# Hawk/HGRN2 block on eight cores: the second tile's norm from its fp32 columns, the other tiles' row factors through DRAM, and a store tile for each weight piece

## Chip, cores and metric

One Trainium2 chip, all 8 cores. The time is device microseconds (us) of the slowest core. Each core works on 2 of the 16 sequences and runs the same program; nothing is exchanged between cores, but they share the chip's memory.

## What is computed

For each sequence (2048 rows of 1024 columns), in bfloat16 matmuls with fp32 sums:

```
h = rms_norm(x, norm_g);  z = h @ w_in            # 8192 columns: xa ga q f i gb gm(a|b)
xa = causal 4-tap conv(xa);  ya = rg_lru(xa) * silu(ga);   out_a = ya @ proj_a
f = lb + (1-lb)*sigmoid(f);  o = hgrn2_chunked(silu(q), 1-f, i, log f)   # 8 heads, chunks of 64
yb = rms_norm(o, g) * silu(gb);                            out_b = yb @ proj_b
x = x + (sigmoid(gma + b)*out_a + sigmoid(gmb + b)*out_b) @ w_out
y = rms_norm(x, final_norm_g)
```

`rms_norm` scales each row of x by 1/sqrt(mean(x*x) + eps): this factor of a row is called its row factor below.

## The kernel before

**Tiles, chunks, groups.** A core's 4096 rows are cut into 8 tiles of 512 (t = 0 to 7). Activations lie feature-major: 128 features on the partitions, 512 rows along the free axis. One tile is 88 *groups* of 8 matmuls each (128x128 weights, 512 moving columns): 8 groups each for xa, q, f, ga, gb, gma, gmb, pa, pb, i and wo. A tile is walked in 4 chunks (c = 4t + ph), and each chunk takes two of the 8 heads (a head is called a unit n). The function `dense_order` writes the order of all 704 groups; `slots(c)` gives each of a chunk's groups a slot k from 0 to 21 (12 slots for the first part, 10 for the second). In tile 0 the eight gma and eight gmb groups are spread four to a chunk over c = 0 to 3.

**Five programs.** Each engine has its own program, which walks the same slots: at each slot it does the group (matmul, or eviction from PSUM), and then what is listed for that slot by hand. The programs are in order; they meet in semaphores. Between the dense groups TensorE (PE) does the small matmuls of the two recurrences: `gates`, `turn_k`, `scores`, `values`, `outputs`, `turn`. VectorE (DVE) does the convolution, the scans, the masks and `norm_o`; ScalarE (ACT) the exponentials and most evictions; GpSimd (POOL) the reciprocal roots, small copies, and the issue of all transfers that convert fp32 to bf16; SyncE (SP) issues the others.

**Weights.** There are 88 weight pieces of 128x1024. `wpk` in DRAM holds them in fp32. 15 are kept in SBUF (`KEPT_PARTS`: i 0 to 3, wo 0 to 7 and q0, f0, q1 alone), each loaded 16 groups before its first use. The other 73 go through a ring of 14 slots and are loaded again for every tile. `STORE` names for each piece a tile: up to it and in it the piece comes from fp32 `wpk` by POOL's queue (line 1460), and in it SP writes it as bf16 to the scratch tensor `wbf` (line 1645); in later tiles SP loads it from `wbf` (line 1640). A load waits until the group that used its slot is done, and, where that one was stored, until the store has landed (lines 1457 and 1638). `STORE` runs through the 16 numbers of `PLAN`, 0 to 4.

**Norm of the input.** Tile 0: fp32 columns of x (`xt`) are loaded into XF, which lies in the memory of GA and GB; the squares are summed by matmuls with ones into a PSUM bank, so that the row factors stand on all partitions (RB), and `HT[0]` gets x*g*RB. Tiles 1 to 7: `columns(t, i)` loads x transposed and converted (POOL's queue, line 1465); SP loads the same rows in row order, ACT takes sums of squares (`row_sums`, line 718), POOL the roots (`roots_x`). The 512 factors then stand one to a partition and must come to all partitions: DVE multiplies the identity with them (`scale_rows`, DG, line 1138), PE multiplies ones with DG in fp32 (line 494, into PS4), ACT copies PS4 to RB (line 723). Then `norm_x(t, k)`, k = 0 to 7 (line 1146), scales HT in place; for tile 1 this is done in c = 2 and 3.

**The end.** Tile 7's last rows are normed by DVE, ACT and SP after the last wo group (`rows`, `last_sums`, `last_root`, `last_scale`, and a multiply of DVE at line 1448).

## Time and profile before

| | |
|---|---|
| median of 3 runs | 1409.87 us (1407.03 to 1410.57) |
| the profiled execution's own time | 1410.83 us |
| span of its slowest core (4) | 1409.3 us |
| spans of the others | 1390.4 to 1407.2 us |
| PE, DVE, ACT, POOL busy (core 4) | 96%, 75%, 65%, 26% |
| DMA | 237 MB moved by core 4 |

The span runs from the first to the last instruction of a core. A busy PE need not be PE at its peak: the matmuls overlap, and so their rate is read from the distance of starts. In a timeline the columns are start, duration, engine, line, operation, output<-input, and in brackets how long the engine had stood idle before and what released it. In a table of windows they are the window, its length, busy us (and number of instructions) of PE, PEld, DVE, ACT and POOL, the granted TensorE clock as a share of full speed, the mean busy share of 16 DMA engines (overlaps can bring it above 1), and GB/s.

### The profile page before, as it was taken

Reading aid. Unit: us, or ns where it says so; the run is one execution under the profiler, and the core shown is the slowest. Engines: PE = TensorE matmul, PEld = TensorE weight load, DVE = VectorE, ACT = ScalarE, POOL = GpSimd, SP = SyncE. Lnnn points to the kernel's source line nnn. Section 1 sums busy time; section 2 is a strip of 40 time slices with the busy share of each in tenths; the row PEclk is TensorE's granted clock in tenths of the full one; section 3 lists DMA queues with packets and bytes.
Section 4 is the critical chain, followed back from the end, with each engine's and each line's share of the span. In section 5 each row is a group of like instructions: output and inputs, shape, how many; then the busy total and the mean of one; then the engine's idle time right before and its main releaser. Section 6 shows DMA issues by size and latency. Waiting matters only on the chain.

```text
span 1409.3 us, 29940 instructions; the slowest of 8 cores (1390.4 to 1409.3 us)
## 1 busy us (share of the span) xinstructions
PE 1354.9 (96%) x7330; PEld 658.0 (47%) x7330; DVE 1053.4 (75%) x1927; ACT 918.5 (65%) x1679; POOL 366.0 (26%) x757
## 2 busy tenths in 40 slices
PE   6899999899999999989999999999999999999996
PEld 2344444444454444444444444454444544444442
DVE  5578888677788776787767887678787787777655
ACT  4677776666676766666765666766666766667732
POOL 4144345332333323223222121121102111101110
PEclk9999999999999999999999999999999999999998
DMA  9997989997999879997799657764367643445351
GB/s 189 181 159 119 181 137 183 175 183 155 192 183 175 188 149 210 183 200 178 185 216 246 153 145 217 202 187 136 110 186 177 187 136 106 143 157 166 99 194 60
DMA packets 115798, 237.03 MB, mean 168 GB/s; under 512 B 12976, under 2 KB 13104, under 8 KB 115632
## 3 DMA queue, kind: packets, MB, share of 16 engines
q0 software_dynamic: 46368, 84.43, 40.8%
q1 hardware_dynamic: 69120, 150.42, 34.1%
q8 instruction: 67, 1.10, 0.3%
...
## 4 chain that ended last, share of the span: by engine, by line
PE 81%; DMA 9%; issue 3%; DVE 3%; POOL 2%; ACT 2%; DVEq 0%; ACTq 0%; SPq 0%; POOLq 0%
PE PS L414 60%; PE PS L409 7%; PE PS L412 7%; DMA WR<-wpk 4%; DMA wbf<-WF 2%; PE PS L432 2%; DMA WF<-wpk 1%; PE PS L486 1%; PE PS L475 1%; PE PS L442 1%; PE PS L472 1%; PE PS L454 1%; PE PS L463 1%; POOL WF L1460 1%; POOL WR L1460 0%
## 5 line engine op out<-in xcount | busy, mean ns | idle before, releaser
L414 PE MATMUL PS<-HT,WF 128*128 128x512 bf16 x3392 | 782.3, 380 | 2.6 <-DMA WF<-wpk 2.6
L414 PEld LDWEIGHTS PS<-HT,WF 128*128 128x128 bf16 x3392 | 325.7, 98 | 362.2 <-issue 8.8
L1460 POOL DMA_DIRECT2D WF<-wpk x277 | 154.4, 564 | 372.1 <-PE PS L414 256.2
L684 ACT ACTIVATE KTT<-PS 128x512 bf16<-128x512 bf16 x64 | 38.2, 596 | 189.3 <-PE PS L442 189.3
L1021 DVE SCALAR_TENSOR_TENSOR XC<-XA,PAR,XC 128x512 f32<-128x512 f32 x192 | 135.8, 748 | 0.2 <-DVE MSK L1196 0.2
L1502 POOL TENSOR_SCALAR SMALL<-SMALL 128x4 f32<-128x4 f32 (+1 forms) x101 | 26.3, 261 | 416.3 <-DVE SMALL L1120 322.4
L1120 DVE TENSOR_REDUCE SMALL<-JNK 128x4 f32<-128x512 f32 x64 | 43.8, 684 | 109.8 <-ACT JNK L711 109.8
L412 PE MATMUL PS<-WR,GB 128*128 128x512 bf16 x512 | 114.5, 382 | 8.6 <-DMA WR<-wpk 4.6
L414 PE MATMUL PS<-SG,WF 128*128 128x512 bf16 x512 | 113.1, 379 | 0.0
L414 PE MATMUL PS<-SGB,WF 128*128 128x512 bf16 x512 | 112.9, 379 | 0.0
L1504 POOL TENSOR_TENSOR SMALL<-SMALL,NHALF 128x4 f32<-128x4 f32 (+1 forms) x101 | 98.1, 971 | 15.0
L1057 DVE TENSOR_TENSOR_SCAN BB<-KEEP,BB 128x512 f32<-128x512 bf16 x64 | 78.2, 1225 | 28.5 <-ACT BB L641 28.5
L1091 DVE TENSOR_TENSOR ATT<-PS,MSK 128x512 bf16<-128x512 f32 x64 | 44.1, 690 | 69.5 <-PE PS L454 69.5
L635 ACT ACTIVATE AA<-PS,DP 128x512 f32<-128x512 f32 x64 | 44.0, 687 | 64.1 <-PE PS L432 64.1
L412 PEld LDWEIGHTS PS<-WR,GB 128*128 128x128 bf16 x512 | 49.5, 98 | 68.1 <-issue 12.3
L414 PEld LDWEIGHTS PS<-SGB,WF 128*128 128x128 bf16 x512 | 49.4, 98 | 57.3 <-issue 0.4
L414 PEld LDWEIGHTS PS<-SG,WF 128*128 128x128 bf16 x512 | 49.4, 98 | 56.6
L699 ACT ACTIVATE SBF<-ST,G 128x128 bf16<-128x128 f32 x192 | 68.9, 392 | 2.7 <-DVE ST L1113 2.2
L630 ACT ACTIVATE GI<-PS,DP 128x512 f32<-128x512 f32 x64 | 43.9, 685 | 40.8 <-PE PS L432 40.8
L409 PE MATMUL PS<-WR,HT 128*128 128x512 bf16 x256 | 58.2, 387 | 4.3 <-DMA WR<-wpk 4.3
L1045 DVE TENSOR_TENSOR_SCAN MM<-AA,HST,XC 128x512 f32<-128x512 f32 x48 | 61.4, 1279 | 0.0
L606 ACT ACTIVATE SG<-PS 128x512 bf16<-128x512 f32 x64 | 38.2, 596 | 34.8 <-PE PS L414 34.8
(137 smaller groups left out, 2240.2 us busy)
## 6 DMA issues: line engine op xcount, KB each, us to landing
WF<-wbf SPq DMA_DIRECT2D x307, 256.0 KB, 3.6
WF<-wpk POOLq DMA_DIRECT2D x277, 256.0 KB, 9.7
...
wbf<-WF SPq DMA_DIRECT2D x73, 256.0 KB, 7.6
...
HT<-xt POOLq DMA_DIRECT2D x28, 256.0 KB, 8.6
WR<-wpk POOLq DMA_DIRECT2D x15, 256.0 KB, 23.7
...
```

Source lines behind the costliest of these rows:

```text
L409: ins = pe.matmul(ps[:, :], HT[t % 2][:, k, j * 128:(j + 1) * 128], W[k // 2][:, (k % 2) * 512:(k % 2 + 1) * 512], start=k == 0, stop=k == 7)
L412: ins = pe.matmul(ps[:, :], GB[:, k, j * 128:(j + 1) * 128], W[k // 2][:, (k % 2) * 512:(k % 2 + 1) * 512], start=k == 0, stop=k == 7)
L414: ins = pe.matmul(ps[:, :], W[0][:, k * 128:(k + 1) * 128], src, start=k == 0, stop=k == 7)
L630: act.activation(GI[:, :], PS[4][:, :], AF.Tanh, bias=dp(72 + n % 8), scale=0.5).then_inc(s.gi, 1)
L635: act.activation(AA[n % 2][:, :], PS[4][:, :], AF.Tanh, bias=dp(80 + n % 8), scale=0.5).then_inc(s.aa, 1)
L699: act.activation(SBF[n % 2][:, i, :], cur, AF.Copy, scale=G3[:, m, i:i + 1]).then_inc(s.sbf[n % 2], 1)
L1021: dve.scalar_tensor_tensor(C[:, :], X[:, k:k + TT], par(P_CW + 8 * k + m), C[:, :], ALU.mult, ALU.add).then_inc(s.conv[n % 2], 1)
L1045: dve.tensor_tensor_scan(MM[n % 2][:, :], AA[n % 2][:, :], XC[n % 2][:, :], h0, ALU.mult, ALU.add).then_inc(s.h, 1)
L1057: dve.tensor_tensor_scan(BB[n % 2][:, :], KEEP[:, :], BB[n % 2][:, :], 0.0, ALU.mult, ALU.add).then_inc(s.bs, 1)
L1091: dve.tensor_tensor(ATT[n % 2][:, :, :], PS[5][:, :].rearrange("p (h t) -> p h t", h=4), MSK[:, :].unsqueeze(1).to_broadcast([128, 4, 128] ...
L1460: pool.dma_start(out=W[:, :], in_=dram["wpk"][p["k"]]).then_inc(sem, 16)
L1504: pool.tensor_tensor(S, S, NHALF[:, 0:w], ALU.pow).then_inc(two, 1)
```

## The change

1. **Norm of tile 1 from fp32 columns.** Its columns go into XF as tile 0's did (`x_next`, four transfers of 512 KB on SP's queue, from c = -1 on), ACT squares them (`squares_next`), DVE adds them up (`squares_sum`), PE multiplies with ones (`ones_next`, two fp32 matmuls of 512 columns), ACT makes RB (`norm_next`), and `norm_x(1, k)` reads XF, in c = 1. Its four row blocks, its four `columns` and its row factors by matmul go. Since XF lies in GA and GB, the gma groups of tile 0 move to c = 2 and its gmb groups to c = 3.
2. **Row factors of tiles 2 to 7 through DRAM.** DG, IDF, PE's and ACT's `scale_rows` go. SP writes the 128x4 factors to a scratch tensor (`rstd_out`, c = 4t+2, k = 0), and after that has landed reads them back as one row of 512 to all partitions (`rstd_in`, k = 6). `norm_x(t+1, 0)` waits for that; it stands at k = 11 instead of 5, and the other seven at k = 12, 17, 20 and in the next chunk at 0, 6, 6, 7.
3. **16 kept pieces.** xa5, f0, xa1 and f6 are kept in the place of q0, f0, q1; `KEPT_LEAD` says how many groups ahead each part is loaded.
4. **A store tile for each piece** (`STORED_IN`; 9 is never, such a piece always comes from fp32).
5. The slots of nearly all other operations on all engines are set anew, those of the last tile too. For c = 4 and up the order of the dense groups is unchanged.

```diff
-KEPT_PARTS = [[PIDX["i", g] for g in range(4)], [PIDX["wo", g] for g in range(4)], [PIDX["wo", g] for g in range(4, 8)],
-              [PIDX["q", 0]], [PIDX["f", 0]], [PIDX["q", 1]]]
+KEPT_ALONE = (("xa", 5), ("f", 0), ("xa", 1), ("f", 6))
+KEPT_PARTS = [[PIDX["i", g] for g in range(4)], [PIDX["wo", g] for g in range(4)], [PIDX["wo", g] for g in range(4, 8)]]
+KEPT_PARTS += [[PIDX[ne]] for ne in KEPT_ALONE]
+KEPT_LEAD = (38, 74, 16, 18, 50, 80, 12)
-PLAN = (3, 3, 0, 4, 2, 4, 3, 1, 4, 2, 3, 4, 3, 4, 2, 3)
-STORE = {k: PLAN[n % len(PLAN)] for n, k in enumerate(k for k in range(NP) if k not in KEPT)}
+STORED_IN = {
+    "xa": (2, 9, 9, 1, 0, 3, 4, 0),
+    "q": (5, 5, 0, 0, 3, 3, 9, 5),
+    "f": (2, 9, 1, 0, 0, 3, 0, 3),
+    "ga": (0, 4, 9, 2, 2, 2, 3, 1),
+    "gb": (3, 4, 2, 0, 3, 3, 4, 5),
+    "gma": (0, 0, 4, 4, 2, 4, 2, 3),
+    "gmb": (9, 5, 1, 1, 4, 3, 2, 3),
+    "pa": (4, 2, 4, 2, 1, 3, 9, 3),
+    "pb": (5, 5, 4, 4, 1, 3, 2, 2),
+    "i": (1, 9, 0, 0, 3, 0, 1, 2),
...
+}
...
-        if 0 <= c < 4:
-            s += first[4 * c:4 * c + 4]
+        if c in (2, 3):
+            s += first[8 * (c - 2):8 * (c - 2) + 4]
...
+        if c in (2, 3):
+            n += first[8 * (c - 2) + 4:8 * (c - 2) + 8]
...
-            def scale_rows(t, j):
-                pe.wait_ge(s.dg, 4 * (t - 1) + j + 1)
...
-                pe.matmul(PS[4][:, CS[j]], ONF[:, :], DG[j][:, :], start=True, stop=True).then_inc(s.rbm, 1)
+            def ones_next(h):
+                pe.wait_ge(s.sxn, 3 * h + 3)
+                pe.matmul(PS[7][:, :], ONF[:, :], XR[2 * h][:, 0:TT], start=h == 0, stop=h == 1).then_inc(s.ones, 1)
...
+            def squares_next(g):
+                act.wait_ge(s.xf[g], 32)
+                if g == 3:
+                    act.wait_ge(s.sxn, 3)
+                act.activation(XR[(0, 1, 2, 1)[g]][:, :], XF[g][:, :], AF.Square).then_inc(s.sx, 1)
+
+            def norm_next():
+                act.wait_ge(s.ones, 7)
+                act.wait_ge(s.ht, 8)
+                act.wait_ge(s.evd, EVD["xa", 0, RAW - 1])
+                act.activation(RB[:, :], PS[7][:, :], AF.Ln, bias=EPSC[:, 0:1], scale=1.0 / D).then_inc(s.sxa, 1)
+                act.wait_ge(s.sxa, 2)
+                act.activation(RB[:, :], RB[:, :], AF.Exp, scale=-0.5).then_inc(s.rb, 1)
...
+            def squares_sum(g):
+                X = XR[(0, 1, 2, 1)[g]]
+                dve.wait_ge(s.sx, 5 + g)
+                dve.tensor_tensor(X[:, 0:TT], X[:, 0:TT], X[:, TT:D], ALU.add).then_inc(s.sxn, 1)
+                if g % 2:
+                    Y = XR[g - 1]
+                    dve.wait_ge(s.sxn, 3 * (g // 2) + 2)
+                    dve.tensor_tensor(Y[:, 0:TT], Y[:, 0:TT], X[:, 0:TT], ALU.add).then_inc(s.sxn, 1)
...
             def norm_x(t, k):
                 H = HT[t % 2]
+                if t == 1:
+                    dve.wait_ge(s.rb, 2)
+                    dve.wait_ge(s.dense, RAW)
+                    dve.scalar_tensor_tensor(H[:, k, :], XF[k // 2][:, (k % 2) * TT:(k % 2 + 1) * TT], par(P_NG + k), RB[:, :], ALU.mult, ALU.mult).then_inc(s.ht, 1)
+                    return
                 if k == 0:
-                    dve.wait_ge(s.rb, t + 1)
+                    dve.wait_ge(s.rsi, 16 * (t - 1))
...
+            def rstd_out(t):
+                sp.wait_ge(s.rx, t - 1)
+                sp.dma_start(out=dram["rstd"][t], in_=SMALL[:, 0:4]).then_inc(s.rso, 16)
+
+            def rstd_in(t):
+                sp.wait_ge(s.rso, 16 * (t - 1))
+                sp.wait_ge(s.ht, 8 * t)
+                rows = dram["rstd"][t].rearrange("p j -> (p j)").unsqueeze(0).to_broadcast([128, TT])
+                sp.dma_start(out=RB[:, :], in_=rows).then_inc(s.rsi, 16)
+
+            def x_next(g):
+                sp.wait_ge(s.ht, 2 * g + 2)
+                sp.dma_start(out=XF[g].rearrange("p (c t) -> p c t", c=2), in_=dram["xt"][1, :, 2 * g:2 * g + 2, :]).then_inc(s.xf[g], 16)
...
-        _at = _p["first"] - 16
+        _at = _p["first"] - KEPT_LEAD[PART_OF[_p["k"]]]
```

## Rows read from the trace of the kernel before

**Rows 1.** Cores: span and mean granted TensorE clock.
```profile
core 4: 1409.3 us, clock 0.991
core 5: 1393.9 us, clock 0.995
```

**Rows 2.** Page: DMA queues (packets, MB, share), then issues (count, KB, us to landing).
```profile
q0 software_dynamic: 46368, 84.43, 40.8%
q1 hardware_dynamic: 69120, 150.42, 34.1%
...
WF<-wbf SPq DMA_DIRECT2D x307, 256.0 KB, 3.6
WF<-wpk POOLq DMA_DIRECT2D x277, 256.0 KB, 9.7
...
WR<-wpk POOLq DMA_DIRECT2D x15, 256.0 KB, 23.7
```

**Rows 3.** Windows of core 4: tile 0, its second chunk alone, most of tile 3.
```profile
0.00:165.00 165.00, 141.41 (x718) 65.80 (x719) 113.83 (x221) 111.78 (x198) 64.98 (x137) 0.98 0.98 168
...
58.20:89.30 31.10, 30.98 (x175) 15.15 (x173) 22.76 (x44) 22.99 (x41) 12.89 (x27) 1.00 1.05 165
...
487.00:661.00 174.00, 169.32 (x922) 82.61 (x921) 130.05 (x236) 114.20 (x211) 51.92 (x101) 0.99 0.91 185
```

**Rows 4.** PE's timeline of core 4 around two row-factor matmuls of tile 2.
```profile
244.02 0.61 PE L494 MATMUL PS<-DG,ONF 128*128 128x128 f32 x4
244.47 1.89 PE L414 MATMUL PS<-HT,WF 128*128 128x512 bf16 x8
246.19 0.61 PE L494 MATMUL PS<-DG,ONF 128*128 128x128 f32 x4
```

**Rows 5.** PE's waits on core 4: total us, times, longest.
```profile
PE PS L486 <- DVE ONB L1126: 9.1, 6, 4.0
...
PE PS L412 <- DMA WR<-wpk: 4.6, 1, 4.6
...
PE PS L494 <- DVE DG L1138: 1.2, 1, 1.2
PE PS L412 <- DVE XR L1004: 1.2, 1, 1.2
```

**Rows 6.** PE's waits on core 5.
```profile
PE PS L486 <- DVE ONB L1126: 2.9, 4, 0.8
...
PE PS L412 <- DMA WR<-wpk: 2.4, 1, 2.4
```

**Rows 7.** Windows of core 4 behind two long idles of PE.
```profile
279.00:282.00 3.00, 3.00 (x8) 1.10 (x9) 0.00 (x0) 0.00 (x0) 1.19 (x6) 0.53 1.09 161
...
604.00:608.00 4.00, 4.00 (x20) 1.76 (x19) 2.35 (x4) 1.45 (x4) 1.06 (x2) 0.74 1.04 205
```

**Rows 8.** Timeline of core 4 near 600 us, all engines.
```profile
598.74 0.53 POOL L1460 DMA_DIRECT2D WF<-wpk  x1 [8.19 <-DMA wbf<-WF]
...
601.84 0.38 PE L486 MATMUL PS<-IDB,ONB 128*128 128x128 bf16 x4 [3.96 <-DVE ONB L1126]
```

**Rows 9.** PE's timeline of core 4 in tile 0, rows with a wait.
```profile
49.59 8.75 PE L409 MATMUL PS<-WR,HT 128*128 128x512 bf16 x32 [4.29 <-DMA WR<-wpk]
...
129.17 0.38 PE L442 MATMUL PS<-IDB,KT 128*128 128x128 bf16 x4 [1.40 <-DVE KT L1084]
```

**Rows 10.** DMA issues of core 4 from 580 to 600 us: us to landing.
```profile
WF<-wbf SPq DMA_DIRECT2D x3, 256.0 KB, 15.6
wbf<-WF SPq DMA_DIRECT2D x3, 256.0 KB, 16.7
```

**Rows 11.** Timeline of core 4 at the end.
```profile
1400.92 2.47 DVE L1153 SCALAR_TENSOR_TENSOR XR<-XR,SMALL,FNG 128x1024 f32<-128x1024 f32 x2
...
1401.56 0.20 ACT L747 ACTIVATE SMALL<-SMALL 128x1 f32<-128x1 f32 x1
...
1403.32 0.74 DVE L1448 SCALAR_TENSOR_TENSOR HT<-HT,SMALL,FNG 128x512 f32<-128x512 f32 x1
```

More of the change, by code:

```diff
@@ L203, in one @@
             return es.enter_context(nc.semaphore(name))
-        self.dense, self.bd, self.kt, self.qk, self.kv, self.o, self.ot, self.ones, self.rbm = [
-            one("pe_" + n) for n in ("dense", "bd", "kt", "qk", "kv", "o", "ot", "ones", "rbm")]
+        self.dense, self.bd, self.kt, self.qk, self.kv, self.o, self.ot, self.ones = [
+            one("pe_" + n) for n in ("dense", "bd", "kt", "qk", "kv", "o", "ot", "ones")]
         self.eva, self.gi, self.aa, self.lnb, self.ax, self.sm, self.lm, self.mm, self.g3, self.eq, self.ek = [
@@ L265, in x_blocks @@
 def x_blocks():
-    seq = [("s", 1, j) for j in range(4)]
+    seq = []
     for t in range(1, NTILES):
@@ L334, in _build @@
         SBF = ring("SBF", 2, [128, 4, 128], BF16)
-        DG = ring("DG", 4, [128, 128], F32)
         XR = ring("XR", 3, [128, D], F32)
@@ L1226, in dve_program @@
-                    if prev and c >= 4 and k == 3:
-                        state(prev[0], 0)
-                    if cur and c < 4 and k == 3:
-                        conv(cur[0], 3)
-                    if ph == 0 and 2 <= t < NTILES and 4 <= c < 31 and k == 3:
-                        rows(t - 2, 2)
+                    if ph == 3 and 0 <= t < NTILES - 1 and c >= 4 and k == 0:
+                        norm_x(t + 1, 4)
+                    if cur and c >= 31 and k == 1:
+                        conv(cur[1], 2)
@@ new lines, in dve_program @@
+                    if cur and 4 <= c < 31 and k == 1:
+                        conv(cur[1], 2)
+                    if cur and 4 <= c < 31 and k == 2:
+                        conv(cur[0], 2)
+                    if prev and c >= 4 and k == 2:
+                        state(prev[0], 0)
+                    if ph == 0 and 2 <= t < NTILES and 4 <= c < 31 and k == 2:
+                        rows(t - 2, 2)
+                    if cur and c < 4 and k == 3:
+                        conv(cur[1], 2)
@@ L1298, in dve_program @@
                         sums_o(prev[0])
-                        out_a(prev[0])
-                    if ph == 0 and 2 <= t < NTILES and 4 <= c < 31 and k == 6:
-                        rows(t - 2, 3)
                     if prev and c >= 31 and k == 7:
                         state(prev[1], 0)
+                    if c == 32 and k == 7:
+                        rows(NTILES - 2, 2)
+                    if ph == 1 and 0 <= t < NTILES - 1 and c < 4 and k == 7:
+                        norm_x(t + 1, 2)
@@ L1378, in dve_program @@
                     if cur and c < 4 and k == 12:
+                        marks_f(cur[1])
+                    if c == 32 and k == 12:
+                        rows(NTILES - 2, 3)
+                    if ph == 2 and 0 <= t < NTILES - 1 and 4 <= c < 31 and k == 12:
+                        norm_x(t + 1, 1)
+                    if prev and c >= 31 and k == 13:
+                        norm_o(prev[1])
+                    if cur and 4 <= c < 31 and k == 13:
                         marks_f(cur[0])
-                    if cur and c < 4 and k == 13:
-                        center_f(cur[0])
+                        sum_f(cur[1])
@@ L1397, in dve_program @@
                         center_f(cur[1])
-                    if cur and c >= 4 and k == 15:
+                    if cur and 4 <= c < 31 and k == 15:
                         marks_f(cur[1])
                         scale_k(cur[0])
-                    if c == 35 and k == 15:
-                        rows(NTILES - 1, 0)
+                    if ph == 3 and 1 <= t < NTILES - 1 and 4 <= c < 31 and k == 15:
+                        rows(t - 1, 1)
+                    if cur and c >= 31 and k == 15:
+                        scale_k(cur[0])
@@ new lines, in pool_program @@
+                    if nxt and c < 4 and k == 12:
+                        halo_out(nxt[0])
+                    if ph == 1 and 1 <= t < NTILES - 1 and 4 <= c < 31 and k == 13:
+                        columns(t + 1, 2)
+                    if ph == 3 and 1 <= t < NTILES - 1 and 4 <= c < 31 and k == 14:
+                        roots_out(t - 1, 2)
+                    if nxt and c < 4 and k == 14:
+                        halo_in(nxt[1])
+                    if cur and c < 4 and k == 15:
+                        keep_h(cur[0])
@@ L1689, in sp_program @@
[L1689 to L1694 removed]
+                    if c == 32 and k == 0:
+                        y_store(NTILES - 2, 1)
+                    if c == 0 and k == 0:
+                        x_next(2)
@@ new lines, in sp_program @@
+                    if c == 6 and k == 7:
+                        sp.dma_start(out=FNG[:, :], in_=dram["fng"]).then_inc(s.ld_fng, 16)
+                    if ph == 3 and 1 <= t < NTILES - 1 and 4 <= c < 31 and k == 7:
+                        x_load(("y", t - 1, 3))
+                    if ph == 0 and 2 <= t < NTILES and 4 <= c < 31 and k == 9:
+                        y_store(t - 2, 3)
+                    if c == 31 and k == 9:
+                        x_last(2)
+                    if ph == 0 and 1 <= t < NTILES - 1 and 4 <= c < 31 and k == 10:
+                        x_load(("s", t + 1, 1))
```

748 lines of the change are left out of this document (381 added, 367 removed), and 1 row of the table STORED_IN.

## The prediction

> **What bounds the kernel now.** I read the cores first. They do the same work, yet core 4 needs 15.4 us more than core 5 [rows 1]; the time is core 4's. Its own execution took 1410.8 us, 1.5 more than the span and 1.0 above the median of the runs, so 0.9 is taken off at the end.
>
> Then PE's timeline. A dense group follows the last one in 1.72 us (from 244.47 to 246.19) [rows 4]. 704 groups make 1211 us; with the small matmuls nearly the whole span is PE's own work, and what PE doesn't do is gained one for one, what it waits is lost one for one. So I read the list of PE's waits next, on both kinds of core. Core 4 waited 9.1 us for ONB and 4.6 for the wo weights, core 5 only 2.9 and 2.4 [rows 5, 6]. After such an idle PE runs at a lower clock for a while: granted 0.53 of full speed for 3 us behind one, 0.74 for 4 us behind another [rows 7], that is, part of the time at 1.2 GHz and the rest at 2.4. They cost another 1.4 and 1.0 us (length times what is missing).
>
> Why does PE wait for ONB? The timeline near 600 us shows it. POOL stood 8.19 us in front of a weight load, because the ring slot's old piece was still being stored to `wbf`; behind the load in POOL's program were the roots that `norm_o` needs; PE lost 3.96 us [rows 8]. So a full DMA system reaches PE through POOL. It is full: the engines' share is 0.98 in tile 0 and still 0.91 in tile 3 [rows 3], and a 256 KB store then takes 16.7 us to land [rows 10].
>
> **Price of the transfers.** Queue 0 is busy for 40.8% of 1409.3 us = 575 us, for 277 + 15 weight loads, 28 of columns (four for each of 7 tiles) and the two gate maps, 322 in all: 1.79 us of the 16 engines each. Queue 1: 481 us for 150.42 MB, 0.84 us for 256 KB, 1.68 for 512 KB [rows 2]. Replacing an fp32 load by a bf16 load saves 0.95.
>
> **The change, part by part.**
>
> *Row-factor matmuls.* Four instructions hold up the next group by 0.45 us (244.02 to 244.47) [rows 4]; two such sets a tile, 7 tiles: 0.45 x 2 x 7 = 6.3 us of PE. The wait for the first DG, 1.2 [rows 5], goes too: **-7.5**. No other PE work fills the place but `ones_next`, two fp32 matmuls, which stand in c = 0 where PE waits anyway (below): 0. Without that cover they cost about four times a bf16 matmul each (0.45 us for two fp32 matmuls of 128 columns, so 1.8 for two of 512). ACT loses 6 copies, DVE 28 products; neither is the bound, 0.
>
> *Row factors back from DRAM.* The reader is `norm_x(t+1, 0)` on DVE at k = 11; behind it on DVE stand `sum_f`, the scans and `scale_k`, for which PE's `turn_k` of the next chunk waits. A slot with its share of small work takes about 1.9 us (167 us a tile by 88 groups). From `rstd_out` at k = 0 to k = 11 there are some 21 us, from `rstd_in` at k = 6 some 9.7. The trace has no such transfer. Bounds: below, 3.6 us each, the median of 256 KB loads [rows 2], hidden, 0; above, 16.7 and 15.6 [rows 10], together 32 us, 11 late. DVE is busy 130 of 174 us there [rows 3], 44 us of slack a tile, or 11 a chunk; but behind k = 11 I give it 3 only. So up to 8 us of PE in each of tiles 2 to 4, none later. Since the transfers also get less crowded (next part), I am nearer the lower end: **+1.5**. The Trainium skill ("DMA: Bandwidth & Descriptors", Anatomy of one DMA) speaks against such a detour: it puts a fixed cost of about 2 us on each transfer, most of it the receipt from the target, and calls HBM the heaviest target. By that alone two in series would be some 4 us, inside the 21, and the term would be 0.
>
> *Store tiles.* Counting `loads()` for both tables (the sums for before, 277, 307 and 15, are those of [rows 2]): fp32 loads per tile, kept ones included, were 88, 68, 63, 50, 23, 0, 0, 0 and become 88, 61, 53, 40, 25, 13, 6, 6; stores 5, 5, 13, 27, 23 become 11, 8, 13, 15, 12, 7. bf16 loads were 0, 5, 10, 23, 50, 73, 73, 73 and become 0, 11, 19, 32, 47, 59, 66, 66. By the prices above, tile 0 is -2 us (6 stores more; four row blocks and four column loads out, four 512 KB columns in), tile 1 -5, tile 2 -10, tile 3 -20, tile 4 -8, tile 5 +17, tiles 6 and 7 +5 each. So 45 us leave the five full tiles, and what comes back lands where there is room. In tile 3 a store is 15 times in a slot's way instead of 27. Of the ONB waits core 4 has 9.1 - 2.9 = 6.2 more than core 5, and with the slow clock behind two of them (1.0 near 600 us, as much taken for the other) 8.2. Bounds: 0 and -8.2; I take **-6.5**.
>
> *Kept pieces.* The first half of wo is now asked for 74 groups ahead, not 16, so its four loads no longer stand with the other four in one burst. The wait for them, 4.6, with 1.4 of slow clock, goes: **-6**. Bounds: 0 to -6. The cover is the ring's lead in c = 2; without it the loads delay others of tile 0.
>
> *Tile 0.* Before, PE waits in c = 0 until i3, the 18th load, lands at 49.6 [rows 9]. gma's four groups are no longer ahead of it: 4 x 1.79 = 7.2 earlier; `x_next` puts four 512 KB blocks into the queue where two were: 3.4 later; i3 at 45.8. PE then has 12 groups done at 45.8 + 4 x 1.73 = 52.7; before it had 14 done at 58.2 and so two groups more of the same order. The four moved groups, done later, cost 6.9: 59.6, **+1.4**. ACT stands at `squares_next(3)` until the last block lands, ahead of `gate_in(0)`; hidden in the same wait. In c = 1 PE has 12 groups, 20.8 us, and about 3.4 of small matmuls, 24.2; DVE has the 22.8 of before [rows 3] and eight `norm_x`, by the like multiply of line 1448 at most 0.74 each [rows 11], so up to 28.7. DVE is 4.5 behind, and turns it back in c = 2, where PE has 20 groups. Bounds 0 and +4.5; `scale_k` of unit 2, for which PE waits next, has two more `norm_x` ahead of it: **+1.5**. From c = 2 to 3 the wait of 1.40 at 129.17 [rows 9] goes, and one of the short waits for ONB (2.9 in 4 on core 5, 0.7 each [rows 6]), because 11 groups instead of 6 stand before `turn_k`: **-2.1**. Together +0.8.
>
> *End.* DVE does tile 7's two `rows` after the last eviction, 2.47 us, and so the last multiply starts at 1403.32, though its factor is there at 1401.76 [rows 11]. Both move ahead of the last eviction: -1.3, and at most -1.6. The wait of 1.2 for XR [rows 5] has its `out_sums` moved ahead of two exponentials: 0 to -1.2, I take -0.9. Together **-2.2**; nothing is bound above +1.
>
> *Slots anew, c = 4 to 30.* Core 5's ONB waits are 0.8 at the longest [rows 6], so there is nearly nothing to gain there; 0, bound +4.
>
> **Sum:** -7.5 + 1.5 - 6.5 - 6 + 0.8 - 2.2 = -19.9. 1410.8 - 19.9 = 1390.9; on the scale of the median **1390 us**. A check from the other side: core 5 had no long waits; 1393.9 - 7.5 - 2.4 + 1.5 + 0.8 - 2.2 = 1384, and the slowest of eight stands some us above it.
>
> **Rivals.**
> - *The full DMA system only waits elsewhere.* All pieces together are loaded from fp32 as often as before (276 ring loads against 277), and c = 2 and 3 of tile 0 now have 36 ring loads in some 80 us at 1.79 each, with stores and five kept loads about 80 us. Then slow cores keep their 13 us of waits: 1390 + 13 = 1403. Against it: the relief is at its greatest where the ONB waits were. Chance 0.15.
> - *Tile 1's norm starves PE.* If ACT's stand at `squares_next(3)` and DVE's 4 us are not hidden and PE runs slow behind them: 4 + 4.5 + 1.5 = 10, 1400. For it: 28.7 us of DVE against 24.2 of PE; against it, PE's long chunk c = 2 behind. 0.10.
> - *The row factors come too late* (the other side). As bounded above, 11 us late and 8 us lost in each of tiles 2 to 4, 24: 1390 + 24 - 1.5 = 1412.5. It decides once out and back need over 24 us, 21 and the 3 of slack; before's 32 us near 600 us speak for it, the 20 us taken from tile 3 against. 0.08.
> - *Two of these at once, or other waits of the new slots*: 1404 to 1412, mostly within 0.3% of before. 0.07.
> - My forecast, 1382 to 1398: 0.60.
>
> **Numbers.** 0.3%, about what a measurement tells from no change, is 4.2 us: faster is below 1405.6. The forecast and the first two rivals end there, 0.60 + 0.15 + 0.10 = 0.85, less 0.01 for the first one's upper end; the fourth is the 0.07 of same, the third slower: faster 0.84, same 0.08, slower 0.08. The range reaches from all bounds at their good ends (-7.5 - 8.2 - 6 - 2.1 - 2.8 = -26.6, 1383, and 3 for the waits of tile 0 that I left alone: 1380) to just past the first rival, 1404; above lie 0.15.
>
> **What would show it.** PE's row-factor matmuls gone, with PE's busy time some 6 us less. `norm_x` of tiles 2 to 4 not idle for the rstd transfer over 3 us. PE's wait for ONB on every core near 3 us; none for WR near 275 us. Cores within 8 us of each other, against 19. DMA share below 0.85 in tile 3. PE's wait in c = 0 ends near 46 us. It is wrong if PE waits over 5 us in c = 1, or if DVE's wait for the rstd transfer leads the list of its waits.

## The result, and the profile after

**The change made the kernel slower.** It took 1423.58 and 1425.63 us, against 1410.22 for the median of four of the kernel before: **1.0109 of its time, 95% interval 1.0074 to 1.0144**. In some executions the cores of one die run at a lower granted clock and take longer (here two more of the change's four, 1465.9 and 1517.77): they are left out of every ratio, and where such an execution was profiled (e10), a core of the other die is read. The forecast was 1390, its range ended at 1404, and it gave slower 0.08.

The list of cores answers to [rows 1]:

```profile
core 4: 1421.7 us, clock 0.987
core 5: 1417.4 us, clock 0.989
```

The eight now lie between 1416.3 and 1421.7: they have drawn together, and each is slower than the slowest was. Something holds all of them alike, and that points to the program's order rather than to one core's transfers. The list of PE's waits on core 4 (line waited for: total us, times, longest; it answers to [rows 5]) names it:

```profile
PE PS L433 <- DVE GB L1054: 12.5, 6, 6.0
PE PS L431 <- DVE GB L1056: 11.4, 7, 2.3
PE PS L433 <- DMA WF<-wpk: 9.6, 4, 6.0
...
PE PS L449 <- DVE XCB L1087: 6.0, 1, 6.0
PE PS L505 <- DVE ONB L1187: 3.6, 3, 2.0
...
PE PS L431 <- DMA WR<-wpk: 0.7, 1, 0.7
```

The waits for ONB and for the wo weights have shrunk as predicted (9.1 to 3.6, 4.6 to 0.7). Three others have come or grown: PE waits 23.9 us for GB, which DVE's evictions of pb make (2.5 before); 6.0 for XCB, the input of the first gates (none before); and 9.6 for weight pieces (2.6 before), of which 6.0 in tile 0 and 3.6 in c = 10. (The list also has 8.4 us at the very start of the span, which were 8.8 before.) What held DVE in front of the evictions is in the list of DVE's waits:

```profile
DVE HT L1217 <- DMA RB<-rstd: 20.3, 4, 9.2
```

The prediction named this wait, at the head of DVE's list, as a sign that it was wrong. It is not at the head: three waits for other engines have larger totals (133.9, 73.0 and 20.5 us), in 26 to 56 pieces each. But its 9.2 us is the longest single wait of DVE, and it leads the waits for transfers. The transfers themselves, by line: issues x6, then us to landing (minimum, median, maximum), first the store of 2 KB and then the read.

```profile
L1748 SPq DMA_DIRECT2D rstd<-SMALL x6: 319/382/497, 242.1 to 1104.0; - x6
...
DMA to landing us min/median/max: 5.0/9.8/19.3
```

```profile
L1754 SPq DMA_DIRECT2D RB<-rstd x6: 319/320/1370, 252.5 to 1116.4; - x6
...
DMA to landing us min/median/max: 9.8/15.2/19.0
```

Tile by tile, from the issue of the store to the landing of the read: tile 2: 26.3 us, tile 3: 30.1, tile 4: 33.7, tile 5: 28.1, tile 6: 21.0, tile 7: 27.1. The prediction's threshold was 24 us. Tile 6 is under it, tile 2 just gets by without a wait of DVE; the other four are the four waits (2.95, 9.18, 4.29 and 3.87 us). The worst, tile 4, as the timeline of all engines shows it (start, duration, engine, line, operation, in brackets the idle time before and its releaser):

```profile
586.25 0.50 SPq L1748 DMA_DIRECT2D rstd<-SMALL  x1
605.70 0.32 SPq L1754 DMA_DIRECT2D RB<-rstd  x1
...
620.10 0.75 DVE L1217 SCALAR_TENSOR_TENSOR HT<-HT,PAR,RB 128x512 bf16<-128x512 bf16 x1 [9.18 <-DMA RB<-rstd]
621.59 2.29 PE L433 MATMUL PS<-HT,WF 128*128 128x512 bf16 x5 [6.01 <-DVE GB L1054]
...
629.47 1.89 PE L431 MATMUL PS<-WR,GB 128*128 128x512 bf16 x8 [1.43 <-DVE GB L1056]
```

The store took 19.3 us, the read, issued 0.1 us after it had landed, 14.2. `norm_x(4, 0)` stood 9.18 us on DVE; behind it were pb's evictions; PE had no free PSUM bank and lost 6.01, and 1.43 at the wo group that reads GB.

The other new wait, in c = 0, in the same kind of rows:

```profile
31.76 3.57 PE L433 MATMUL PS<-HT,WF 128*128 128x512 bf16 x8 [5.98 <-DMA WF<-wpk]
...
35.93 1.99 ACT L744 ACTIVATE XR<-GA 128x1024 f32<-128x1024 f32 x2
37.08 0.69 DVE L1200 TENSOR_TENSOR XR<-XR 128x512 f32<-128x512 f32 x1 [8.10 <-ACT XR L744]
...
40.70 1.06 ACT L744 ACTIVATE XR<-GB 128x1024 f32<-128x1024 f32 x1 [1.83 <-DMA GB<-xt]
41.36 0.58 PE L449 MATMUL PS<-XCB,WXb 128*128 128x512 bf16 x1 [6.03 <-DVE XCB L1087]
```

f1's weights end PE's wait 3.0 us later than before (31.76, then 28.79). ACT evicts f1 and only then squares the columns of tile 1 (35.93). DVE stands for that 8.10 us at `squares_sum`, and `round_x`, which makes XCB, is behind it in its program: 40.7 us, where the kernel before had it at 30.2. PE waits 6.03.

**How far behind, and where.** A list of waits leaves out the slow clock and the waits that only replaced others. So for each kernel the starts of PE's 64 `turn` groups (one for each head of each tile) were taken from its timeline and those of the kernel before on core 5, the undelayed core of [rows 6], were subtracted. From turn 6 on the work in front of the n-th is the same. Core 5 of each, but core 4 of the change and core 1 of e10:

| turn (chunk) | before, 4 | change | e6 | e7 | e5 | e9 | e3 | e8 | e10 | e11 | e12 |
|---|---|---|---|---|---|---|---|---|---|---|---|
| 6 (c=4) | 2.0 | 7.9 | 6.7 | 7.4 | -0.3 | 2.8 | 1.0 | 3.0 | 1.1 | 3.5 | 1.3 |
| 18 (c=10) | 5.8 | 5.3 | 3.2 | 3.9 | -3.9 | 1.2 | -1.6 | -0.7 | -2.6 | -0.2 | -2.4 |
| 20 (c=11) | 5.8 | 12.9 | 9.3 | 9.6 | 1.8 | 2.0 | -1.6 | 5.3 | -0.3 | 0.4 | -1.7 |
| 28 (c=15) | 11.3 | 21.2 | 10.1 | 9.7 | 0.2 | 1.9 | -1.9 | 3.5 | -2.1 | 1.2 | -2.8 |
| 34 (c=18) | 13.7 | 20.3 | 9.1 | 8.8 | -0.7 | 1.9 | -2.0 | 2.5 | -3.0 | 0.3 | -3.7 |
| 36 (c=19) | 15.3 | 27.2 | 10.0 | 12.2 | -0.1 | 2.8 | -2.0 | 3.2 | -2.3 | 1.0 | -3.0 |
| 63 (end) | 15.4 | 31.1 | 10.4 | 12.1 | -0.2 | 4.4 | -2.5 | 3.4 | -2.9 | 0.5 | -3.6 |

Read the change's column downwards: 7.9 us behind at the end of tile 0, and then steps in the chunks of the norm of tile 3 (+7.6 from turn 18 to 20), tile 4 (+9.5 from 11.7 at turn 26), tile 5 (+6.9 from turn 34) and tile 7 (+4.8, from 26.4 at turn 50). Between them it runs nearly level. So both rivals that cost time came true together, and the lateness also in tiles 5 and 7, in which it had been given nothing.

The step at tile 3 is mostly of another kind. DVE waited there 2.95 us for the factors, but POOL stood 9.43 us behind a store of weights, and late roots, `norm_o` and evictions followed, the chain of [rows 8]:

```profile
444.56 0.53 POOL L1552 DMA_DIRECT2D WF<-wpk  x1 [9.43 <-DMA wbf<-WF]
...
446.71 0.69 DVE L1187 TENSOR_TENSOR ONB<-PS,SMALL 128x512 bf16<-128x512 f32 x1 [3.79 <-POOL SMALL L1596]
...
448.81 1.89 PE L433 MATMUL PS<-HT,WF 128*128 128x512 bf16 x8 [1.36 <-DVE GB L1054]
```

e1, e5 and e8 keep this step with no wait for factors left, and e10 and e11 take it away.

### The profile page after: what moved, and what is told of

Its sections match the earlier page's. It is cut to its first block, busy times and chain, and to the rows that moved or that the text cites. A ratio compares the mean times of both kernels' runs of the same rounds, so it can differ in the third digit from the quotient of the medians.

```text
span 1421.7 us, 29547 instructions; the slowest of 8 cores (1416.3 to 1421.7 us)
## 1 busy us (share of the span) xinstructions
PE 1346.3 (95%) x7135; PEld 652.1 (46%) x7278; DVE 1050.3 (74%) x1904; ACT 920.7 (65%) x1672; POOL 365.0 (26%) x751
## 4 chain that ended last, share of the span: by engine, by line
PE 76%; DMA 11%; DVE 5%; issue 4%; ACT 1%; POOL 1%; SPq 0%; DVEq 0%; ACTq 0%; POOLq 0%
PE PS L433 56%; PE PS L428 7%; PE PS L431 6%; DMA RB<-rstd 3%; DMA WF<-wpk 3%; DMA rstd<-SMALL 2%; DMA WR<-wpk 2%; PE PS L449 2%; DVE GB L1054 1%; DMA wbf<-WF 1%; PE PS L459 1%; PE PS L494 1%; PE PS L505 1%; PE PS L491 1%; PE PS L471 1%
## 5 line engine op out<-in xcount | busy, mean ns | idle before, releaser
L433 PE MATMUL PS<-HT,WF 128*128 128x512 bf16 x3224 | 759.7, 382 | 26.5 <-DVE GB L1054 12.5
L433 PEld LDWEIGHTS PS<-HT,WF 128*128 128x128 bf16 x3328 | 318.9, 98 | 376.7 <-issue 35.1
L1181 DVE TENSOR_REDUCE SMALL<-JNK 128x4 f32<-128x512 f32 x64 | 43.8, 684 | 133.9 <-ACT JNK L731 133.9
L431 PE MATMUL PS<-WR,GB 128*128 128x512 bf16 x503 | 114.0, 383 | 13.7 <-DVE GB L1056 11.4
L1594 POOL TENSOR_SCALAR SMALL<-SMALL 128x4 f32<-128x4 f32 (+1 forms) x100 | 22.7, 227 | 384.2 <-DVE SMALL L1181 263.9
L433 PE MATMUL PS<-SGB,WF 128*128 128x512 bf16 x504 | 113.2, 379 | 4.2 <-DMA WF<-wpk 3.6
L433 PE MATMUL PS<-SG,WF 128*128 128x512 bf16 x508 | 112.6, 379 | 0.2
L1596 POOL TENSOR_TENSOR SMALL<-SMALL,NHALF 128x4 f32<-128x4 f32 (+1 forms) x100 | 93.9, 939 | 14.9 <-POOL SMALL L1594 0.2
L1118 DVE TENSOR_TENSOR_SCAN BB<-KEEP,BB 128x512 f32<-128x512 bf16 x64 | 77.7, 1219 | 20.5 <-ACT BB L661 20.5
L719 ACT ACTIVATE SBF<-ST,G 128x128 bf16<-128x128 f32 x192 | 72.4, 394 | 7.9 <-DVE ST L1174 6.3
L433 PEld LDWEIGHTS PS<-SGB,WF 128*128 128x128 bf16 x512 | 49.1, 98 | 61.9 <-issue 5.6
L433 PEld LDWEIGHTS PS<-SG,WF 128*128 128x128 bf16 x512 | 49.4, 98 | 56.7
L1584 POOL COPY HST<-MM 128x1 f32<-128x1 f32 x48 | 14.1, 294 | 221.2 <-DVE MM L1106 221.2
L698 ACT ACTIVATE EP<-BB 128x512 bf16<-128x512 f32 x64 | 39.6, 618 | 37.9 <-DVE BB L1132 34.0
## 6 DMA issues: line engine op xcount, KB each, us to landing
HT<-xt POOLq DMA_DIRECT2D x24, 256.0 KB, 10.5
```

The lines of the kernel that those rows point to most:

```text
L431: ins = pe.matmul(ps[:, :], GB[:, k, j * 128:(j + 1) * 128], W[k // 2][:, (k % 2) * 512:(k % 2 + 1) * 512], start=k == 0, stop=k == 7)
L433: ins = pe.matmul(ps[:, :], W[0][:, k * 128:(k + 1) * 128], src, start=k == 0, stop=k == 7)
L719: act.activation(SBF[n % 2][:, i, :], cur, AF.Copy, scale=G3[:, m, i:i + 1]).then_inc(s.sbf[n % 2], 1)
L1118: dve.tensor_tensor_scan(BB[n % 2][:, :], KEEP[:, :], BB[n % 2][:, :], 0.0, ALU.mult, ALU.add).then_inc(s.bs, 1)
L1596: pool.tensor_tensor(S, S, NHALF[:, 0:w], ALU.pow).then_inc(two, 1)
```

## The experiments

Theory A: the row factors come too late for k = 11, and the rest of the change is innocent. Theory E: `squares_sum` ahead of `round_x` costs the 7 us in c = 0. Theory C: the two tables are a gain. e1 to e4 shared one chip (kernel before there: 1404.85 us median), e5 to e8 another (1409.04), e9 to e12 a third (1408.50); the measure is always the ratio to the kernel before on the same chip.

**e1, the norm later.** Four slots in DVE's program, nothing else:

```diff
-                    if ... 4 <= c < 31 and k == 11:      norm_x(t + 1, 0)
-                    if ... 4 <= c < 31 and k == 12:      norm_x(t + 1, 1)
-                    if ... c >= 4 and k == 17:           norm_x(t + 1, 2)
-                    if ... 4 <= c < 31 and k == 20:      norm_x(t + 1, 3)
+                    k == 18, 19, 20, 21:                 norm_x(t + 1, 0 to 3)
```

> The changed kernel with one edit: norm_x(t+1, 0 to 3) of tiles 2 to 7 stand on VectorE at k = 18, 19, 20, 21 of chunk 4t+2 instead of 11, 12, 17, 20; the transfers of the row factors are issued where they were. Theory A (the row factors come back from DRAM later than their first reader stands, and hold up everything behind it on VectorE): the longest lateness, 9.2 us, is less than the 7 slots (13 us) of the move, so VectorE no longer waits for RB, the 23 us that the changed kernel loses against core 5 of before from tile 2 on go, and the time is 1401 to 1405. Rival B (the new slots of c = 4 to 30 or the new store tiles make TensorE wait, not the row factors): the time stays at 1418 to 1424.

Measured 0.9984 (0.9973 to 0.9994). 0.0125 of 1405 us is 17.6 us back (the change's own interval is 5 us either way), from two operations seven slots later and two others three and one. DVE's wait for the read of RB is gone from its list on all eight cores, and the transfers are as slow as before, 9.8/14.4/17.0 us for the read: they are only not waited for. PE's waits on core 6:

```profile
PE PS L520 <- DVE SS L1248: 9.6, 2, 9.2
PE PS L449 <- DVE XCB L1087: 9.2, 1, 9.2
PE PS L505 <- DVE ONB L1187: 4.8, 4, 2.0
PE PS L431 <- DVE GB L1056: 4.2, 2, 2.6
```

GB has gone from 23.9 us to 5.1 (the line above, and 0.9 at L433); XCB stays. The steps at tiles 4, 5 and 7 are gone. The one at tile 3 stays: 6.1 us from turn 18 to 20 in the mean of the eight cores, 7.5 in the change. Theory A holds for tiles 4, 5 and 7, and cannot hold alone.

**e2, no way through DRAM.** The change with `scale_rows` on DVE, PE and ACT put back for tiles 2 to 7 (DG, IDF; f6 is not kept, for their room); `norm_x` at the change's slots.

```diff
-                    dve.wait_ge(s.rsi, 16 * (t - 1))
+                    dve.wait_ge(s.rb, t + 1)
+                    if ph == 2 and 1 <= t < NTILES - 1 and 4 <= c < 31 and k == 3:   # and k == 4
+                        scale_rows(t + 1, 0)   # PE, four a tile
```

> The changed kernel with part 2 undone: the row factors of tiles 2 to 7 reach all partitions by DG and fp32 matmuls again, in the slots of before; norm_x where the change has it; f6 not kept, for want of room. Theory A: TensorE has 0.89 us more work in each of 6 tiles and none of the 23 us of waits: 1423.6 - 23 + 5.3 = 1406, between 1402 and 1410. Rival B: it only gains work, 1424 to 1430.

Measured 0.9990 (0.9979 to 1.0001): the same gain as e1 by the other way. PE's waits on core 5 are 8.6 for XCB and 7.5 for GB, in seven of at most 1.5: a small wait for GB in each tile is left although the factors are in time. e9 comes back to it.

**e3, the two tables alone,** in the kernel before: `STORED_IN` and `KEPT_LEAD` with xa5, f0 and xa1 kept (f6 has no room beside DG).

> The kernel before with parts 3 and 4 alone: the new store tiles, wo's first half loaded 74 groups ahead, xa5, f0 and xa1 kept in the place of q0, f0, q1 (f6 not, for want of room). Theory C (the tables take away the waits for ONB and for wo's weights that the slow cores have): 1410 - 12 = 1398, cores within 8 us of each other, ONB wait near 3 us on all, none for WR near 275 us. Rival D (the total traffic is the same, so it waits elsewhere): 1406 to 1412.

Measured 0.9949 (0.9932 to 0.9965), 7.2 us faster than the kernel before, and the cores within 3.7 us of each other. PE's waits on its slowest core, 6:

```profile
PE PS L424 <- DMA WR<-wpk: 6.6, 1, 6.6
PE PS L501 <- DVE ONB L1141: 2.9, 4, 0.8
```

ONB is at core 5's value of before on every core; no WR wait is left at wo. The wait for i's weights in c = 0 has grown from 4.3 us (core 4 before) to 6.6, in the mean of eight cores from 3.4 to 5.8. Theory C holds, and with it the reading that the slow cores were slow by transfers.

**e4, the squares of tile 1 behind the gates.**

```diff
-                    if c == 0 and k == 5:      squares_next(0 to 3)     # ACT; squares_sum at k = 5, 6 (DVE)
+                    if c == 0 and k == 10:     squares_next(0 to 3)     # squares_sum too
-                    if c == 0 and k == 7:      ones_next(0)             # PE; (1) at k = 10
+                    if c == 0 and k == 13:     ones_next(0), ones_next(1)
```

> The changed kernel with one edit in c = 0: squares_next, squares_sum and ones_next stand behind the gates of both units (ScalarE and VectorE at k = 10, TensorE at k = 13) instead of ahead of them. Theory E (the squares of tile 1 on ScalarE and VectorE stand in the chain from the last q/f group to the first gates matmul): TensorE's wait of 6.0 us for XCB goes, of which some 1 to 2 us come back as waits for the later RB; 1423.6 - 5 = 1418, between 1416 and 1420. Rival F (c = 0 waits for its weights whatever stands there): the wait reappears at the i groups, 1422 to 1425.

Measured 1.0056 (1.0036 to 1.0075), 7.4 us (0.0053) back. The first gates on core 4 start at 30.60 and not at 41.36, and in their place PE waits 2.6 us for the sums at `ones_next`:

```profile
30.60 0.38 PE L449 MATMUL PS<-XCB,WXb 128*128 128x512 bf16 x1 [0.48 <-DVE XCB L1086]
...
43.73 1.10 PE L511 MATMUL PS<-XR,ONF 128*128 128x512 f32 x2 [2.62 <-DVE XR L1203]
```

DVE's wait for RB is 14.1 us (20.3 in the change). Theory E holds, and most of the other loss is left.

**e5, e1 and e4 together.**

> The changed kernel with the edits of e1 and e4 together: norm_x(t+1, 0..3) at k = 18, 19, 20, 21 of chunk 4t+2, and in c = 0 squares_next and squares_sum at k = 10 with both ones_next at k = 13. The two losses were measured one at a time against the kernel before on one chip: e1 0.9984 where the change is 1.0109 (-17.6 us), e4 1.0056 (-7.5 us). Theory A+E (two separate waits, both of the schedule's slots): they add, 1.0109 - 0.0125 - 0.0053 = 0.993 of before (1395 us where before is 1405), with neither the wait of PE for the columns of chunk 1 nor one for the row factors left. Rival (what is saved in tile 0 is given back to a later wait for weights or store groups): 0.996 to 0.999.

Measured 0.9960 (0.9945 to 0.9975): the rival's figure, 4 us short of the sum. But the sum rests on the change's own ratio, which is known to 0.0035, so the shortfall is within noise, and neither is decided. What the table does show is a loss beside the two: -3.9 at turn 18, +1.8 at turn 20. In c = 10, where tile 3's factors are fetched, 5.7 us are lost that no late factor causes (DVE did not wait for RB). It is the step that e1 kept, so it is no reason for the shortfall.

**e6, the two transfers on ACT's queue.** Why are they slow? Here ACT issues the store at k = 0 and the read at k = 5; all else is the change.

```diff
-                sp.dma_start(out=RB[:, :], in_=rows).then_inc(s.rsi, 16)
+                act.dma_start(out=RB[:, :], in_=rows).then_inc(s.rsi, 16)
```

> The changed kernel with the two transfers of the row factors issued on ScalarE's own queue (the store at k = 0, the read at k = 5 of chunk 4t+2) and not on SyncE's; norm_x stays at the change's slots. Theory Q (the landings are late because on SyncE's queue these transfers stand behind the weights' and its program comes late to the read): the store lands in 2 to 5 us and the read in 4 to 8, VectorE waits little for RB, and the time falls by 10 to 17 us against the change, to 0.999 to 1.004 of before. Rival T (the transfers themselves are slow, 128 rows of 16 bytes out and one row of 2 KB to 128 partitions back): the read still lands 10 to 19 us after its issue, and the ratio stays at 1.006 to 1.011.

Measured 1.0023 (0.9988 to 1.0058), 12 us back. The store and the read, by line on core 1:

```profile
DMA to landing us min/median/max: 1.9/7.2/14.3
```

```profile
DMA to landing us min/median/max: 7.3/10.0/12.9
```

The store is 2.6 us faster in the median and the read 5.2; in the means over all eight cores 3.9 each (10.5 to 6.6, 14.6 to 10.7). DVE's wait for the read is gone from this core's list. So a part of the lateness was SP's queue. SP's program had a smaller part: in the change the read was issued 0.1 us after the store had landed in tiles 2, 4 and 7, but 1.9 us after it in tile 6, 3.9 in tile 3 and 7.1 in tile 5. e6 did not shorten that (3.0 us in the mean of six tiles and eight cores, 2.2 in the change). The rest stays on either queue: 14.3 us for 2 KB even on one that carries almost nothing else. Theory Q and rival T each have a share.

**e7, a plain read in place of the broadcast.**

```diff
-                rows = dram["rstd"][t].rearrange("p j -> (p j)").unsqueeze(0).to_broadcast([128, TT])
+                rows = dram["fng"][:, 0:TT]
```

> The changed kernel whose read of the row factors takes another tensor of DRAM, in which each partition has 2 KB of its own, in place of one 2 KB row read 128 times over; it waits for the same store and is issued at the same place. It leaves out the row factors of tiles 2 to 7 as the rows' numbers: its output is of other numbers, its work the same. Theory B (the broadcast read of one row is what is slow): this read lands in 4 to 8 us where the broadcast took 9.8 to 19.0, the waits of VectorE for RB shrink to one or two, and the ratio falls to 1.000 to 1.005. Rival (any transfer issued there lands that late, since the queues are full of weights, or it was issued late): landing 10 us and more, ratio 1.008 to 1.011.

Measured 1.0010 (0.9992 to 1.0028), 14 us back, the ratio that theory B named. But the landing is nearer the rival's figure:

```profile
L1754 SPq DMA_DIRECT2D RB<-fng x6: 333/438/1120, 250.4 to 1105.6; - x6
...
DMA to landing us min/median/max: 10.9/12.4/15.6
```

A plain 256 KB read at the same place is 2.8 us faster in the median and 3.4 in the worst case, no more. DVE's wait for it is 10.4 us in three waits, half of 20.3. The lesson is in the size of the answer: from the store's issue to the read's landing it now takes 24.4 us in the mean of six tiles and eight cores, not 27.2, and these 3 us gave 14 (5 either way). They are not the broadcast's alone: the stores landed 1.8 us sooner too, though nothing of theirs was changed, and e1's broadcast reads have a median of 14.4 on eight cores, beside 14.7 in the change and 13.0 here. The plain read also takes a tensor that was not written just before, which is not told apart from the broadcast.

**e8, from the other side.** The kernel before, with the tables of e3 and tiles 2 to 7 through DRAM, `norm_x(t+1, 0 to 3)` at k = 18 to 21; the first two tiles as before.

> The kernel before with the change's tables (e3, 0.9949) and its way of the row factors of tiles 2 to 7 through DRAM, with norm_x(t+1, 0..3) at k = 18 to 21 of chunk 4t+2; the first two tiles' norm stays as before. The row-factor matmuls that go are 6 times 0.89 us by the trace of before. Theory (the three parts are separate, and only the slots of norm_x and tile 0 cost): e3 less 5.3 us, 0.991 of before, some 1392 us where before is 1405. Rival 1 (moving norm_x late delays the first chunk of the next tile): 0.995 or more, with a wait of PE in c = 4t+3 or at the tile's end. Against e5 (0.993 expected) it tells what the first part of the change is worth when nothing waits for it: within 2 us by this theory.

Measured 0.9952 (0.9934 to 0.9970), no better than the tables alone, though six tiles have no row-factor matmuls. The table: they do give 0.9 us each (e8 at turn 34, 2.5, against 3.4 just before), but turn 18 to 20 costs 6.0. Core 5's timeline in that stretch:

```profile
435.95 0.53 POOL L1468 DMA_DIRECT2D WF<-wpk  x1 [6.76 <-DMA wbf<-WF]
...
438.11 0.69 DVE L1138 TENSOR_TENSOR ONB<-PS,SMALL 128x512 bf16<-128x512 f32 x1 [4.41 <-POOL SMALL L1512]
...
439.54 1.89 PE L431 MATMUL PS<-HT,WF 128*128 128x512 bf16 x8 [1.62 <-DVE GB L1005]
...
443.92 8.75 PE L429 MATMUL PS<-WR,GB 128*128 128x512 bf16 x32 [2.27 <-DVE GB L1007]
```

All eight cores have this step, 5.5 to 7.2 us from turn 18 to 21; e3 has it on none. It is the chain of [rows 8] again, as in the change's tile 3: a stored piece holds its ring slot, POOL stands in front of the next load for 6.76 us, the roots behind it are late, DVE's `norm_o` and the evictions behind that are late, and PE pays. The piece is pb4. Its store was issued at 424.42, 8.4 us later than in e3 (416.04), and 6.3 after the read of the row factors.

**e9, the early norm without the way through DRAM:** e2 with e4's edit. It also holds the change's other slots and its end, which e3 does not.

> The changed kernel with the row factors of tiles 2 to 7 by matmuls again (as in e2, f6 not kept) and in c = 0 squares_next and squares_sum at k = 10, both ones_next at k = 13 (as in e4): the tables and the second tile's early norm, without the way through DRAM. e2 was 0.9990, and 7.5 us less by e4's edit make 0.9937. Theory (the second tile's early norm is worth nothing or a loss once its own wait is gone, as e5 at 0.996 against e8 at 0.9952 says): the same as the tables alone, 0.9949 within 0.002. Rival (it is worth the 1.4 to 3 us that its matmuls were less, and the way through DRAM hid that in e5): 0.992 to 0.9935.

Measured 0.9933 (0.9908 to 0.9958), between theory (0.9949) and rival, its interval over both. The ratio does not price the early norm, since the end alone differs by 3.4 us (10.3 us behind the last matmul in e3, 6.9 here). The turns do: at turn 18, behind the norm of tile 1, e9 and e3 both stand at -0.1 in the mean of eight cores. No gain of the early norm is seen. The timeline of e9 on core 5 shows the small wait that e2 left over, one in each tile:

```profile
777.88 7.07 PE L433 MATMUL PS<-WR,GB 128*128 128x512 bf16 x32 [1.01 <-DVE GB L1078]
```

0.95 to 1.17 us in each of the six chunks c = 4t+2, with factors that are in time: two `norm_x` at k = 11 and 12, ahead of pb's evictions, are by themselves 1 us too much there.

**e10, one read only:** e8 with the broadcast read for tile 2 alone.

> e8 (the tables, and the row factors of tiles 2 to 7 through DRAM with norm_x late) with the broadcast read for tile 2 alone: it leaves out the reads for tiles 3 to 7, whose norm then takes the factors of tile 2, so its output is of other numbers; the 2 KB stores stay. e8 lost 5 to 6 us in c = 10, where a store of weights issued 6 us after the broadcast read landed 11.5 us later and held GpSimd, its rsqrt of the head sums, VectorE and at last TensorE. Theory M (the read of 256 KB in the crowded queue is what holds that store): 5 us less than e8, 0.9915 of before, and no wait of PE for GB in c = 10. Rival (the store is late by itself, or by VectorE's late norm): as e8, 0.995.

Measured 0.9923 (0.9897 to 0.9949). On core 1 the step from turn 18 to 20 is 2.3 us and not 6.0; a wait for GB of 1.7 is left. The four cores of its die have 0.7 to 2.3, and no core of e8 less than 5.5. So the read is the larger part of that loss; the two ratios (e8 0.9952) lie on two chips and their intervals overlap, so it is the step that bears this out, not the time.

**e11, pb4 stored later:** one number in e8's table.

```diff
-    "pb": (5, 5, 4, 4, 1, 3, 2, 2),
+    "pb": (5, 5, 4, 4, 5, 3, 2, 2),
```

> e8 with one entry of the table changed: piece pb4 is stored in tile 5 and not in tile 1, whose groups are computed in c = 10 (the store that landed 11.5 us after its issue there). Price: pb4 is loaded in fp32 (512 KB) and not in bf16 (256 KB) in three more tiles. Theory M: the wait in c = 10 goes, 4 to 6 us less than e8, 0.991 to 0.992 of before. Rival (the next load or store takes its place behind the same read): 0.994 to 0.996.

Measured 0.9925 (0.9895 to 0.9955), an interval over theory and rival. The step from turn 18 to 20 is 0.6 us, but a later one of 2.7 took back some of it on this core (0.4 at turn 20, 3.1 at turn 21). Up to turn 21 the eight cores lose 0.9 to 3.3 us, 1.9 in the mean, where e8 loses 6.2. Theory M holds for most of the step.

**e12, and the norm behind `scale_k`.**

```diff
                     if cur and c >= 4 and k == 19:
                         scale_k(cur[1])
                         scan_h(cur[1])
+                    if ph == 2 and 0 <= t < NTILES - 1 and 4 <= c < 31 and k == 19:
+                        norm_x(t + 1, 1)
```

> e11 with norm_x(t+1, 0) and (t+1, 1) behind scale_q, conv, out_b, input_h and behind scale_k, scan_h of the same k = 18 and 19 (they stood in front), (t+1, 2) and (t+1, 3) at the end of k = 20 and 21. In e8 TensorE waited 2.5 us in four waits of up to 0.7 for the state that stands behind scale_k, and gave back 0.8 to 1.0 us after each 0.9 us that a row-factor matmul had cost before. Theory S (that give-back is VectorE's order of norm_x before scale_k): 3 to 5 us less than e11, 0.988 to 0.989 of before, and no wait for TST in the list. Rival (the same work of VectorE only pushes another operation on the path): within 1 us of e11.

Measured 0.9919 (0.9889 to 0.9948): the lowest ratio of all, but by 0.0006 (0.8 us) from e11's, not to be told apart from it, which is the rival's answer. Theory S falls: TST is still waited for (2.5 us in four waits of up to 0.7), and from turn 34 to 36 the kernel still gives back 0.7. The order within the slots is not the cause. Four more products of DVE stand in that stretch; that they are the cause was not tested.

e3, e8 and e10 to e12 are built on the kernel before and lack the change's end, 10.2 to 10.3 us behind the last matmul against 6.9. The tables with that end and nothing else were not run.

## Why the prediction was wrong

*Row factors back from DRAM, +1.5: this step failed.* From turn 6 to the end the change loses 23.2 us on core 4; e1's edit gave 17.6 of the time back. The bound of 8 us a tile was about sound (the largest step is 9.5), "32 us, 11 late" was what tile 4 showed (33.7), and the threshold of 24 us was near: 26.3 just passed. Two things were wrong. The first is the path: behind `norm_x` the step counted `sum_f`, the scans and `scale_k`, and not pb's evictions, for which PE waited 23.9 us. The second is where in the range it was put: near the lower end, because "the transfers also get less crowded", and for tiles 2 to 4 alone. In most of tile 3 the share of the DMA engines has not fallen, 0.93 against 0.91 in [rows 3]. And where the two transfers stand, the engines are full in late tiles too. The windows of core 4 are most of tile 3, and tile 5 and tile 7 from the store's issue to the read's landing:

```profile
490.00:664.00 174.00, 165.44 (x880) 80.22 (x897) 126.85 (x228) 111.52 (x207) 47.77 (x92) 0.98 0.93 174
...
763.00:791.00 28.00, 27.84 (x156) 13.88 (x158) 14.23 (x28) 19.06 (x33) 8.91 (x20) 1.00 0.99 186
...
1104.00:1131.00 27.00, 26.84 (x154) 13.45 (x155) 13.64 (x27) 18.60 (x34) 5.50 (x12) 1.00 0.96 194
```

In tile 7 the kernel before showed 0.66 at the same place, 11 us earlier:

```profile
1093.00:1120.00 27.00, 27.00 (x158) 13.96 (x155) 19.04 (x38) 18.21 (x35) 4.36 (x7) 1.00 0.66 197
```

The new store tiles moved loads into tiles 5 to 7, as the prediction's own count says (+17, +5, +5 us), but it did not carry this over to the transfers.

The row that should have decided was the one at hand for the same engine and moment, [rows 10], 16.7 and 15.6; a median of 3.6 over 307 loads says little of two transfers issued at one fixed place of each tile. The Trainium skill ("DMA: Bandwidth & Descriptors", Anatomy of one DMA) gives a fixed cost of about 2 us for a DMA on GpSimd's path. On ACT's queue one store did land in 1.9; the median there was 7.2 and on SP's 9.8: some 2 us was the floor here, and the price was the queueing. The same page of the Trainium skill (Queues, rings and completion order) says that each DMA engine serves the rows of the queues by turns, a packet at a time. That a nearly empty row is then served sooner agrees with e6, where both transfers landed 3.9 us sooner in the mean.

*Tile 0, "hidden in the same wait": this step failed too.* The wait counted on was that for i3 near 46 us; but ACT's and DVE's stand fell ahead of it, in front of `round_x`, and the gates stood before i in PE's order. The rival had about the right sum (10 us; at turn 6 the change stands at 7.9 and the kernel before, on the same core, at 2.0, and e4 gave 7.4 back) with another place, c = 0 and not c = 1, and the feared overload of DVE in c = 1 left no such wait.

*Slots anew, 0, bound +4: mis-sized.* About 1 us at each wo group behind two early `norm_x`, 6.0 us of waits in e9's six where e3 has 1.2 in three. That alone cancels the matmuls that were saved there. And the step of 5.7 in c = 10, of store and read together, had no term at all. The part looked at ONB's waits, which were short, and not at pb's evictions, ahead of which the first `norm_x` had been put.

*Row-factor matmuls, -7.5: right as to PE's work.* The steps of -0.9 at turns 10, 18, 26, 34, 42 and 50 are two sets of 0.45, six times; tile 1's went with the first part. But in e11 and e12 each is followed in tiles 3, 5, 6 and 7 by +0.6 to 1.0 a few turns on, so that some 3 of the 5.3 us come back.

*Store tiles -6.5 and kept pieces -6: right in kind, too large.* Both waits went, and the cores drew together, to within 5.4 us and in e3 3.7. e3 measured 7.2 us for both. Of the 12.5, 2.4 came back at i's weights in c = 0 (3.4 to 5.8 in the mean). The rival by which relief only moves the waits was thus a small part of the truth.

*End, -2.2: right in kind, too small.* The last multiply now starts 0.1 us behind its factor, where it was 1.56 [rows 11]:

```profile
1417.54 0.20 ACT L777 ACTIVATE SMALL<-SMALL 128x1 f32<-128x1 f32 x1
1417.86 0.75 DVE L1540 SCALAR_TENSOR_TENSOR HT<-HT,SMALL,FNG 128x512 f32<-128x512 f32 x1 [0.87 <-ACT SMALL L777]
```

The wait for XR before the last groups is 1.1, as before 1.2: that -0.9 did not come. But from the end of the last matmul to the end of the span core 4 needs 6.8 us where it needed 9.9, and so do the others (6.8 to 7.1): 3.1 gained, since SP's last transfers of y are issued earlier too.

**The sum** again, with what the runs gave: norm too early for its factors, and its new slots, 17.6 (e1) for 1.5; tile 0, 7.4 (e4) for 0.8; the tables 5.3 less than 12.5 (e3); the stall in c = 10, 5.7 (e5), for which there was no term; and the end, 0.9 better. 1390 + 16.1 + 6.6 + 5.3 + 5.7 - 0.9 = 1422.8, beside 1423.58 and 1425.63. The terms of e1 and e4 are uncertain by 5 us each, and both were taken from the change's own ratio, so the close fit is in part luck. The two rivals had been given 0.08 and 0.10 as if they shut each other out. They sit in different tiles and do not, and the case of both stood in the list at 1404 to 1412, less than their own prices add up to.
